# Hyena projection: the third projection's short convolution in two column parts

## The chip, the cores and the metric

One NeuronCore of one Trainium2 chip runs the whole layer in one launch. The metric is the device time of one execution in microseconds, as the median of several runs. Engines are called PE (TensorE), ACT (ScalarE), VectorE (DVE in the rows), POOL (GpSimd) and SP (SyncE, which here only issues DMAs).

## The reference

One layer of a diffusion trunk: adaLN modulation, a mixer (Hyena branch and retention branch, gated and merged), then an expert-choice mixture of experts. The change touches only the start of the Hyena branch: the normalised tokens h (2048 latent, 128 context, 1024 channels) are projected to three groups of 512 channels, each passes a centred depthwise convolution of width 3, and the product of the first two goes into a long convolution by FFT.

```python
def short_conv(x, w, b):
    xp = jnp.pad(x, ((0, 0), (pad, pad), (0, 0)))
    y = b
    for j in range(SHORT_CONV):
        y = y + xp[:, j:j + L] * w[j]
    return y
...
z = short_conv(proj[..., :3 * D_HYENA], p["hy_conv_w"], p["hy_conv_b"])
v, x1, x2 = jnp.split(z, 3, axis=-1)
u = v * x1
y = bidir_long_conv(u, h_fwd, h_bwd) + u * p["hy_bias"]
return y * x2
```

## The kernel before, in words

The kernel is a row of stages (phases), each a block with one hand-written program for each engine, and each with its own buffers and semaphores. A stage's SP program ends with waits for all stores of the stage; the next stage's loads come behind them.

The stage of the change is `phase_hyena_in` (from L1098). It keeps all tokens in SBUF, channels on partitions, split in a high and a low part. The loops are: 4 rounds i of 128 channels (CB), in each 3 projections m, in each 5 column blocks b of 436 tokens (the last 432; NB = 5, `COLUMNS`). A column block is 24 matmuls (8 slices of channels, three each: L71 to L73) into one of four PSUM banks pz. ACT copies each finished block into z, a row of 2180 columns with zero pads at both ends and between latent and context tokens (`columns`, L1280 to L1289). When all five blocks of a projection are in z, ACT computes the centre tap and the bias into c in one instruction of 2178 columns (L1316), and VectorE adds the two outer taps in two more (`convolve`, L1345 to L1352). z is one buffer for all: the first z copy of the next projection waits until the second outer tap is done (L1284).

Projections 0 and 1 go into c slots 0 and 1, and VectorE multiplies them to u (L1375, L1378). Projection 2 goes into slot 0 again, and SP stores it as x2 (L1191, in the last round L1197).

u is transformed in nine steps k, put between the products by the table `LATER` (L1149): steps 0 to 4 of round i stand in projection 2 after its half blocks 5 to 9, steps 5 to 8 in the next round's projection 0, and in the last round directly behind the last product. Step k on PE is `turn(k)`, two transposes into pt (L1222; step 8, the context tokens, is one, L1218), and then `stage(k - 1)`, four matmuls into ps (L1230). VectorE copies each turned tile (`turned`, L1335 to L1343; the last into uc, L1339). ACT copies each stage's result to us (`spectrum`, L1274 to L1278). The step takes turns on single buffers:

```python
def stage(i, g):
    pe.wait_ge(VT.sem, VT.at(i, f"T{g}"))
    pe.wait_ge(AS.sem, AS.at(i, f"S{g - 1}") if g else AS.at(i - 1, f"S{GR - 1}"))
```

So stage g waits for turned copy g and for spectrum g - 1; `turn(g)` waits for turned copy g - 2. Turned copy g waits for stage g - 2.

Each engine works strictly in its program's order, which is written out by hand. In projection 2, ACT does: z copy of block b, spectrum k - 1 of the step that stands there; after block 4 the tap, then spectrum 3; in the last round spectra 4 to 7 behind it. VectorE does in projection 2: turned copies 0 to 4, in the last round also 5 to 8, and then `convolve(i, 2)`. SP does in a round: four spectrum stores, the next weights (L1169), the x2 store (L1191), four more spectrum stores, the store of uc (L1195); in the last round the x2 store (L1197) stands behind all of these. Then SP waits for the x2, uctx and uspec stores.

The next stage (`phase_middle`) begins with SP's loads from L1486 on; its first matmuls (L1574) need the first loaded pair.

## Time and profile before

| | us |
|---|---|
| three runs | 3418.08, 3420.57, 3425.08 |
| median | 3420.57 |
| the profiled execution, its own time | 3417.76 |
| its span (first to last instruction) | 3415.5 |
| PE busy in it | 3189.0 (93%) |
| VectorE busy | 1602.9 (47%) |
| ACT busy | 1269.8 (37%) |
| mean granted clock of TensorE | 0.963 |

The span is 2.3 us shorter than the time of the same execution. All times of rows are from the start of this span. The stage of the change lies between about 595 and 939 us of it. In a timeline row the number in square brackets is the idle time of the engine before it, with what ended it; a granted clock of 1.00 is 2.4 GHz and 0.50 is 1.2 GHz. Matmuls overlap, so the time given for one is longer than their spacing.

### The profile page before, as it was taken

Reading aid. Unit: us, or ns where it says so; the run is one execution under the profiler, and the core shown is the slowest. Engines: PE = TensorE matmul, PEld = TensorE weight load, DVE = VectorE, ACT = ScalarE, POOL = GpSimd, SP = SyncE. Lnnn points to the kernel's source line nnn. Section 1 sums busy time; section 2 is a strip of 40 time slices with the busy share of each in tenths; the row PEclk is TensorE's granted clock in tenths of the full one; section 3 lists DMA queues with packets and bytes.
Section 4 is the critical chain, followed back from the end, with each engine's and each line's share of the span. In section 5 each row is a group of like instructions: output and inputs, shape, how many; then the busy total and the mean of one; then the engine's idle time right before and its main releaser. Section 6 shows DMA issues by size and latency. Waiting matters only on the chain. (4 is left out here: it accounts for less than half of the span.)

```text
span 3415.5 us, 51856 instructions
## 1 busy us (share of the span) xinstructions
PE 3189.0 (93%) x19543; PEld 2717.1 (80%) x19543; DVE 1602.9 (47%) x2955; ACT 1269.8 (37%) x1953; POOL 375.8 (11%) x358
## 2 busy tenths in 40 slices
PE   7899998999889699999989975999999999999996
PEld 2488887899745689989987764898888888899995
DVE  5423322433246442333225557555555555565556
ACT  4743442422243031222114542444444443444435
POOL 1011111000034100000000002111111111111122
PEclk9899999999999799999999986999999999999998
DMA  8633333322199761432115443555555555555557
GB/s 332 243 120 111 105 107 100 134 67 71 58 363 353 247 193 58 129 99 88 69 51 201 158 163 130 185 191 184 187 179 183 175 175 175 180 198 195 192 207 274
DMA packets 282678, 565.68 MB, mean 166 GB/s; under 512 B 23464, under 2 KB 162472, under 8 KB 278329
## 3 DMA queue, kind: packets, MB, share of 16 engines
q1 hardware_dynamic: 258063, 503.84, 42.7%
q0 software_dynamic: 15456, 54.88, 5.4%
q10 hardware_dynamic: 8976, 4.46, 0.4%
q8 instruction: 123, 2.02, 0.2%
q14 instruction: 60, 0.49, 0.0%
HBM read 434.45 MB, written 128.64 MB: 165 GB/s over the span
## 5 line engine op out<-in xcount | busy, mean ns | idle before, releaser
L71 PE MATMUL experts_bank<-experts_xT_high,experts_w_high_gu 128*128 128x272 f32 x2048 | 598.0, 292 | 6.2 <-DVE experts_w_low_gu L3032 5.5
L73 PE MATMUL experts_bank<-experts_xT_high,experts_w_low_gu 128*128 128x272 f32 x2048 | 591.9, 289 | 0.0
L72 PE MATMUL experts_bank<-experts_xT_low,experts_w_high_gu 128*128 128x272 f32 x2048 | 589.6, 288 | 0.0
L71 PEld LDWEIGHTS experts_bank<-experts_xT_high,experts_w_high_gu 128*128 128x128 f32 x2048 | 385.9, 188 | 19.5 <-issue 12.3
L72 PEld LDWEIGHTS experts_bank<-experts_xT_low,experts_w_high_gu 128*128 128x128 f32 x2048 | 387.1, 189 | 3.9
L73 PEld LDWEIGHTS experts_bank<-experts_xT_high,experts_w_low_gu 128*128 128x128 f32 x2048 | 386.0, 188 | 0.0
L3032 DVE TENSOR_TENSOR experts_w_low_gu<-experts_w_raw_gu,experts_w_high_gu 128x1024 fp32r<-128x1024 f32 x256 | 302.6, 1218 | 12.5 <-ACT experts_w_high_gu L2828 12.5
L2828 ACT ACTIVATE experts_w_high_gu<-experts_w_raw_gu 128x1024 fp32r<-128x1024 f32 x256 | 257.1, 1047 | 14.5 <-DMA experts_w_raw_gu<-in_w_stream 14.5
L71 PE MATMUL merge_pg<-merge_hT_high,merge_w_gates_high 128*128 128x436 f32 (+1 forms) x640 | 232.1, 363 | 12.0 <-DVE merge_hT_low L2097 12.0
L72 PE MATMUL merge_pg<-merge_hT_low,merge_w_gates_high 128*128 128x436 f32 (+1 forms) x640 | 231.3, 361 | 0.0
L73 PE MATMUL merge_pg<-merge_hT_high,merge_w_gates_low 128*128 128x436 f32 (+1 forms) x640 | 230.9, 361 | 0.0
L71 PE MATMUL experts_bank<-experts_w_high_d,experts_hid_high 128*128 128x512 f32 x512 | 209.7, 410 | 6.3 <-DVE experts_hid_low L3107 6.3
L72 PE MATMUL experts_bank<-experts_w_low_d,experts_hid_high 128*128 128x512 f32 x512 | 203.7, 398 | 0.0
L73 PE MATMUL experts_bank<-experts_w_high_d,experts_hid_low 128*128 128x512 f32 x512 | 202.2, 395 | 0.0
L71 PE MATMUL hyin_pz<-hyin_hT_high,hyin_w_high 128*128 128x436 f32 (+1 forms) x480 | 176.6, 368 | 16.1 <-DVE hyin_hT_low L1358 16.1
L3101 DVE TENSOR_TENSOR experts_full<-experts_bank,experts_act_g 128x256 f32<-128x256 f32 x128 | 54.4, 425 | 286.1 <-issue 143.9
L2071 ACT ACTIVATE merge_gate<-merge_pg 128x436 f32<-128x436 f32 (+1 forms) x80 | 41.4, 532 | 363.8 <-PE merge_pg L73 363.7
L73 PE MATMUL hyin_pz<-hyin_hT_high,hyin_w_low 128*128 128x436 f32 (+1 forms) x480 | 173.3, 361 | 0.0
L72 PE MATMUL hyin_pz<-hyin_hT_low,hyin_w_high 128*128 128x436 f32 (+1 forms) x480 | 173.1, 361 | 0.0
L3170 POOL TENSOR_TENSOR experts_spare<-experts_spare 128x1 f32<-128x1 f32 x46 | 51.3, 1127 | 1034.6 <-DVE experts_ye L3133 874.2
L2882 ACT ACTIVATE experts_hid_high<-experts_full 128x256 fp32r<-128x256 f32 x128 | 53.6, 419 | 283.5 <-DVE experts_full L3101 281.8
L2873 ACT ACTIVATE experts_act_g<-experts_bank 128x272 f32<-128x272 f32 x128 | 50.9, 398 | 289.1 <-PE experts_bank L73 286.8
(395 smaller groups left out, 6586.5 us busy)
## 6 DMA issues: line engine op xcount, KB each, us to landing
experts_w_raw_gu<-in_w_stream SPq DMA_DIRECT2D x256, 512.0 KB
experts_w_raw_d<-in_w_stream SPq DMA_DIRECT2D x128, 512.0 KB, 6.7
filters_wm<-in_w_mod SPq DMA_DIRECT2D x12, 2048.0 KB, 11.9
merge_hT<-scratch_hT SPq DMA_DIRECT2D x32, 436.0 KB, 7.3
scratch_h<-out_row SPq DMA_DIRECT2D x17, 520.0 KB, 3.0
x_early<-in_xs SPq DMA_DIRECT2D x17, 512.0 KB, 5.4
scratch_hT<-tokens_hT SPq DMA_DIRECT2D x17, 512.0 KB, 4.2
scratch_qkT<-tokens_qkT SPq DMA_DIRECT2D x17, 512.0 KB, 2.8
```

What stands on the lines that cost most here:

```text
L71: pe.matmul(out, lhs[0], rhs[0], start=start, stop=False)
L72: pe.matmul(out, lhs[0], rhs[1], start=False, stop=False)
L73: return pe.matmul(out, lhs[1], rhs[0], start=False, stop=stop)
L2071: act.activation(gate[:, c % 2, j, 0:n], pg[:, c % 2, j, 0:n], ACT.Sigmoid)\
L2828: act.activation(wh[kind][:, n % RINGS[kind], :], raw[kind][:, r, :], ACT.Copy).then_inc(*AW.inc(name))
L2873: act.activation(act_g[:], pg[:, 0:SLOTS], ACT.Silu).then_inc(*AG.inc(f"g{f}"))
L2882: act.activation(hh[:, f % 2, :], full[:, f % 2, :], ACT.Copy).then_inc(*AH.inc(f"h{f}"))
L3032: v.tensor_tensor(wl[kind][:, w, :], raw[kind][:, n % STAGES[kind], :], wh[kind][:, w, :].bitcast(F32), ALU.subtract).then_inc(*VW.inc(name))
L3101: v.tensor_tensor(full[:, f % 2, :], pu[:, 0:CAP], act_g[:, 0:CAP], ALU.mult).then_inc(*VG.inc(f"m{f}"))
L3170: g.tensor_tensor(spare[:, column:column + 1], spare[:, 0:1], spare[:, 0:1], ALU.add)\
```

## The change

The convolution of projection 2 is cut at column 1744 of z, where the last column block begins (`EDGE`): part "2" is columns 1 to 1743, part "3" the remaining 435. ACT computes the centre tap of part "2" directly behind the z copy of block 3, ahead of the spectrum that stands there, and the tap of part "3" where the whole tap stood. VectorE puts the first outer tap of part "2" behind turned copy 2 and the second behind turned copy 3. The outer taps of part "3" stand behind copy 4, in the last round behind copy 7 and ahead of copy 8. The waits for the finished convolution (SP's two x2 stores and ACT's first z copy of the next round) are on the new step b3. Projections 0 and 1 keep one part each. The instructions per round rise from 9 to 12 for the three convolutions; what is computed is the same. The order of SP and PE is not changed.

```diff
--- before.py
+++ after.py
@@ -1142,9 +1142,11 @@
         turns, stages = [f"T{g}" for g in range(GR)] + ["TC"], [f"S{g}" for g in range(GR)]
         PZ = counted("pe_z", sum(zs, []))
         PT, PS = counted("pe_turn", turns), counted("pe_stage", stages)
-        AZ = counted("act_z", sum([zs[m] + [f"c{m}"] for m in range(3)], []))
+        AZ = counted("act_z", sum([zs[m] + [f"c{m}"] for m in range(2)], []) + zs[2][:NB - 1] + ["c2", zs[2][NB - 1], "c3"])
+        EDGE = COLUMNS[NB - 1][0]
+        SPAN = {"0": (1, ZW - 1), "1": (1, ZW - 1), "2": (1, EDGE), "3": (EDGE, ZW - 1)}
         AS = counted("act_stage", stages)
-        VC = counted("dve_conv", ["a0", "b0", "a1", "b1", "ul", "u", "a2", "b2"])
+        VC = counted("dve_conv", ["a0", "b0", "a1", "b1", "ul", "u", "a2", "b2", "a3", "b3"])
         VT = counted("dve_turn", turns)
         LATER = {(2, 5 + k): k for k in range(5)} | {(0, 4 + k): 5 + k for k in range(4)}
 
@@ -1187,13 +1189,13 @@
                         store_stage(i, g)
                     if i + 1 < CB:
                         weights(i + 1, 1)
-                        sp.wait_ge(VC.sem, VC.at(i, "b2"))
+                        sp.wait_ge(VC.sem, VC.at(i, "b3"))
                         sp.dma_start(d["x2"][i], c[:, 0, 1:ZW - 1]).then_inc(xst, 16)
                     for g in range(4, GR):
                         store_stage(i, g)
                     sp.wait_ge(VT.sem, VT.at(i, "TC"))
                     sp.dma_start(d["uctx"][:, P * i:P * i + P], uc[:]).then_inc(cst, 16)
-                sp.wait_ge(VC.sem, VC.at(CB - 1, "b2"))
+                sp.wait_ge(VC.sem, VC.at(CB - 1, "b3"))
                 sp.dma_start(d["x2"][CB - 1], c[:, 0, 1:ZW - 1]).then_inc(xst, 16)
                 retire(sp, s)
                 sp.wait_ge(xst, 16 * CB + HAD)
@@ -1281,12 +1283,23 @@
                     at, n = COLUMNS[b]
                     act.wait_ge(PZ.sem, PZ.at(i, zs[m][b]))
                     if b == 0:
-                        act.wait_ge(VC.sem, VC.at(i, f"b{m - 1}") if m else VC.at(i - 1, "b2"))
+                        act.wait_ge(VC.sem, VC.at(i, f"b{m - 1}") if m else VC.at(i - 1, "b3"))
                     lat = min(n, LAT - at)
                     mm = act.activation(z[:, place_of(at):place_of(at) + lat], pz[:, bank(i, m, b), 0:lat], ACT.Copy)
                     if lat < n:
                         mm = act.activation(z[:, place_of(LAT):place_of(LAT) + n - lat], pz[:, bank(i, m, b), lat:n], ACT.Copy)
                     mm.then_inc(*AZ.inc(zs[m][b]))
+
+                def middle_tap(i, m, name, last):
+                    lo, hi = SPAN[name]
+                    act.wait_ge(AZ.sem, AZ.at(i, last))
+                    if m == 0:
+                        act.wait_ge(xst, i * 16 + HAD)
+                        act.wait_ge(h_dve, len(PIECES))
+                    else:
+                        act.wait_ge(VC.sem, VC.at(i - 1, "u") if m == 1 else VC.at(i, "u"))
+                    act.activation(c[:, m % 2, lo:hi], z[:, lo:hi], ACT.Identity,
+                                   bias=conv[:, i:i + 1, m, 3], scale=conv[:, i:i + 1, m, 1]).then_inc(*AZ.inc(f"c{name}"))
 
                 split(0, 0)
                 for m in range(len(PIECES)):
@@ -1304,17 +1317,12 @@
                             for half in range(2):
                                 if half:
                                     columns(i, m, b)
+                                    if (m, b) == (2, NB - 2):
+                                        middle_tap(i, 2, "2", zs[2][b])
                                 k = LATER.get((m, 2 * b + half))
                                 if k and (m == 2 or i) and (m, b, half) != (2, NB - 1, 1):
                                     spectrum(i if m == 2 else i - 1, k - 1)
-                        act.wait_ge(AZ.sem, AZ.at(i, zs[m][NB - 1]))
-                        if m == 0:
-                            act.wait_ge(xst, i * 16 + HAD)
-                            act.wait_ge(h_dve, len(PIECES))
-                        else:
-                            act.wait_ge(VC.sem, VC.at(i - 1, "u") if m == 1 else VC.at(i, "u"))
-                        act.activation(c[:, m % 2, 1:ZW - 1], z[:, 1:ZW - 1], ACT.Identity,
-                                       bias=conv[:, i:i + 1, m, 3], scale=conv[:, i:i + 1, m, 1]).then_inc(*AZ.inc(f"c{m}"))
+                        middle_tap(i, m, "3" if m == 2 else str(m), zs[m][NB - 1])
                     spectrum(i, 3)
                 for g in range(4, GR):
                     spectrum(CB - 1, g)
@@ -1342,14 +1350,19 @@
                     v.wait_ge(PS.sem, PS.at(i, f"S{g - 2}") if g >= 2 else PS.at(i - 1, f"S{g + GR - 2}"))
                     v.tensor_copy(ut[:, g % 2, :], pt[:, g % 2, 0:256]).then_inc(*VT.inc(f"T{g}"))
 
-                def convolve(i, m):
-                    v.wait_ge(AZ.sem, AZ.at(i, f"c{m}"))
-                    for step, (tap, off) in (("a", (0, 0)), ("b", (2, 2))):
-                        if step == "b":
-                            v.wait_ge(VC.sem, VC.at(i, f"a{m}"))
-                        v.scalar_tensor_tensor(c[:, m % 2, 1:ZW - 1], z[:, off:off + ZW - 2],
-                                               conv[:, i:i + 1, m, tap], c[:, m % 2, 1:ZW - 1],
-                                               ALU.mult, ALU.add).then_inc(*VC.inc(f"{step}{m}"))
+                def outer_tap(i, m, name, step):
+                    lo, hi = SPAN[name]
+                    tap = {"a": 0, "b": 2}[step]
+                    if step == "a":
+                        v.wait_ge(AZ.sem, AZ.at(i, f"c{name}"))
+                    else:
+                        v.wait_ge(VC.sem, VC.at(i, f"a{name}"))
+                    v.scalar_tensor_tensor(c[:, m % 2, lo:hi], z[:, lo - 1 + tap:hi - 1 + tap], conv[:, i:i + 1, m, tap],
+                                           c[:, m % 2, lo:hi], ALU.mult, ALU.add).then_inc(*VC.inc(f"{step}{name}"))
+
+                def convolve(i, m, name):
+                    outer_tap(i, m, name, "a")
+                    outer_tap(i, m, name, "b")
 
                 split(0, 0)
                 for m in range(len(PIECES)):
@@ -1366,9 +1379,9 @@
                     if i:
                         for k in range(5, GR + 1):
                             turned(i - 1, k)
-                    convolve(i, 0)
+                    convolve(i, 0, "0")
                     split(i, 2)
-                    convolve(i, 1)
+                    convolve(i, 1, "1")
                     v.wait_ge(VC.sem, VC.at(i, "b1"))
                     by_n2 = lambda m: c[:, m, 1:1 + LAT].rearrange("p (a b) -> p b a", b=N2)
                     v.wait_ge(PT.sem, PT.at(i - 1, "TC"))
@@ -1379,12 +1392,18 @@
                      .then_inc(*VC.inc("u"))
                     if i + 1 < CB:
                         split(i + 1, 0)
-                    for k in range(5):
+                    for k in range(3):
                         turned(i, k)
+                    outer_tap(i, 2, "2", "a")
+                    turned(i, 3)
+                    outer_tap(i, 2, "2", "b")
+                    turned(i, 4)
                     if i + 1 == CB:
-                        for k in range(5, GR + 1):
+                        for k in range(5, GR):
                             turned(i, k)
-                    convolve(i, 2)
+                    convolve(i, 2, "3")
+                    if i + 1 == CB:
+                        turned(i, GR)
 
 
 def phase_middle(nc, d, s):
```

## Rows read from the trace of the kernel before

**Rows 1.** Table of stretches: engines' busy us (instructions), clock, DMA share, GB/s.
```profile
625.00:920.00 295.00, 295.00 (x1520) 267.46 (x1519) 97.76 (x73) 82.05 (x119) 0.00 (x0) 1.00 0.18 54
...
938.70:955.00 16.30, 7.71 (x22) 3.88 (x24) 4.60 (x13) 5.54 (x13) 2.49 (x2) 0.50 0.96 341
960.00:1000.00 40.00, 39.77 (x214) 20.09 (x215) 21.36 (x62) 17.83 (x33) 17.78 (x16) 1.00 1.03 364
2032.00:2110.00 78.00, 25.57 (x399) 21.75 (x400) 60.16 (x322) 8.86 (x15) 20.36 (x54) 0.51 0.36 123
```

**Rows 2.** PE's timeline, last block and tail: start us, us, line; idle before.
```profile
916.86 0.70 PE L1230 MATMUL hyin_ps<-hyin_ut,hyin_f1u 64*128 64x256 f32 x4
...
920.27 0.70 PE L1230 MATMUL hyin_ps<-hyin_ut,hyin_f1u 64*128 64x256 f32 x4
...
923.61 0.70 PE L1230 MATMUL hyin_ps<-hyin_ut,hyin_f1u 64*128 64x256 f32 x4 [2.27 <-ACT hyin_us L1277]
...
925.09 1.23 PE L1230 MATMUL hyin_ps<-hyin_ut,hyin_f1u 64*128 64x256 f32 x4 [0.23 <-ACT hyin_us L1277]
...
927.10 1.22 PE L1230 MATMUL hyin_ps<-hyin_ut,hyin_f1u 64*128 64x256 f32 x4 [0.16 <-ACT hyin_us L1277]
...
942.62 2.08 PE L1574 MATMUL middle_bank<-middle_ks,middle_tg 64*128 64x512 f32 x4 [12.30 <-DMA middle_tg<-in_tg]
```

**Rows 3.** ACT's timeline, same stretch.
```profile
913.34 0.54 ACT L1286 ACTIVATE hyin_z<-hyin_pz 128x436 f32<-128x436 f32 x1 [1.97 <-PE hyin_pz L73]
914.20 0.60 ACT L1277 ACTIVATE hyin_us<-hyin_ps 128x512 f32<-128x512 f32 x1 [0.33 <-PE hyin_ps L1230]
...
920.78 2.20 ACT L1316 ACTIVATE hyin_c<-hyin_z,hyin_conv 128x2178 f32<-128x2178 f32 x1
922.89 0.57 ACT L1277 ACTIVATE hyin_us<-hyin_ps 128x512 f32<-128x512 f32 x1
...
930.36 0.60 ACT L1277 ACTIVATE hyin_us<-hyin_ps 128x512 f32<-128x512 f32 x1 [1.41 <-PE hyin_ps L1230]
```

**Rows 4.** VectorE's timeline, same stretch.
```profile
916.97 0.42 DVE L1343 COPY hyin_ut<-hyin_pt 128x256 f32<-128x256 f32 x1 [2.98 <-PE hyin_pt L1222]
920.38 0.42 DVE L1343 COPY hyin_ut<-hyin_pt 128x256 f32<-128x256 f32 x1 [2.98 <-PE hyin_pt L1222]
...
928.97 5.00 DVE L1350 SCALAR_TENSOR_TENSOR hyin_c<-hyin_z,hyin_conv,hyin_c 128x2178 f32<-128x2178 f32 x2
```

**Rows 5.** SP's timeline: after round 0's products, and the end of the stage.
```profile
685.77 0.51 SPq L1169 DMA_DIRECT2D hyin_w_hy<-in_w_hy  x1
689.93 0.33 SPq L1191 DMA_DIRECT2D scratch_x<-hyin_c  x1
...
931.39 0.51 SPq L1195 DMA_DIRECT2D scratch_uctx<-hyin_uc  x1
934.00 0.33 SPq L1197 DMA_DIRECT2D scratch_x<-hyin_c  x1
938.77 0.32 SPq L1486 DMA_DIRECT2D middle_ks<-scratch_kspec  x1
```

**Rows 6.** SP's own waits from 931 to 943 us.
```profile
SPq L1160 <- DMA scratch_x<-hyin_c: 2.2, 1, 2.2
```

**Rows 7.** DMA issues, 933.5 to 935 us: count, KB, us to landing.
```profile
scratch_x<-hyin_c SPq DMA_DIRECT2D x1, 1089.0 KB, 4.0
```

**Rows 8.** Groups by form, 600 to 925 us, VectorE then ACT: count, busy, mean ns.
```profile
L1350 DVE SCALAR_TENSOR_TENSOR hyin_c<-hyin_z,hyin_conv,hyin_c 128x2178 f32<-128x2178 f32 x22 | 54.7, 2488 | 108.6 <-ACT hyin_c L1316 108.2
...
L1358 DVE TENSOR_TENSOR hyin_hT_low<-hyin_c,hyin_hT_high 128x1744 fp32r<-128x1744 f32 x4 | 7.9, 1975 | 2.5 <-ACT hyin_hT_high L1295 2.5
...
L1316 ACT ACTIVATE hyin_c<-hyin_z,hyin_conv 128x2178 f32<-128x2178 f32 x12 | 26.5, 2212 | 0.4
L1286 ACT ACTIVATE hyin_z<-hyin_pz 128x436 f32<-128x436 f32 x48 | 25.3, 536 | 114.2 <-PE hyin_pz L73 79.7 <-DVE hyin_c L1350 34.5
...
L1295 ACT ACTIVATE hyin_hT_high<-hyin_c 128x1744 fp32r<-128x1744 f32 x4 | 6.6, 1661 | 3.1 <-DMA hyin_c<-scratch_hT 3.1
```

## Prediction

> **What bounds the kernel now.** I read the table of stretches first, then PE's, ACT's, VectorE's and SP's timelines around the end of the projection stage. From 625 to 920 us PE is busy in all of its 295 us, at a granted clock of 1.00 [rows 1]. The four rounds of 360 products are PE-bound; VectorE is busy for 98 us and ACT for 82, and nothing that either does there costs time unless PE comes to wait for it. So the rounds proper can't get faster. What this edit can reach is the end: after the last product (about 920.9) PE has only the rest of the transforms, and the next stage's first matmul stands at 942.62 [rows 2], 21.7 us later. The next stage starts with loads, and those start at 938.77 [rows 5], when SP's closing waits are over. The last one that it waits for is the store of the third projection, issued at 934.00 [rows 5] and landed 4.0 us later [rows 7], at 938.0; the queue's own waits name it too, with 2.2 us [rows 6]. So the chain is: last product, ACT's centre tap, VectorE's two outer taps, the store, its landing, the next stage.
>
> In that chain the taps do not start when ACT is done. ACT's tap ran 920.78 to 922.98 [rows 3], but VectorE starts its pair at 928.97 [rows 4], because its program order puts the turned copies 5 to 8 ahead of it, and these wait for PE. PE is slow there because each stage needs the spectrum before it out of the one ps buffer: stage 4 waited 2.27 us, until 923.61 [rows 2], for spectrum 3, which ACT did only at 922.89, behind the 2.21 us tap [rows 3]. Then stages 5 and 6 follow at 925.09 and 927.10 [rows 2], and spectrum 7 comes at 930.36 [rows 3].
>
> **The change part by part.**
>
> *The last part's tap on ACT.* 2178 columns take 2.212 us [rows 8]. 435 columns take 0.44 by proportion, the lower bound. The upper bound is 0.67: the 436-column copy takes 0.536, and the tap is dearer than a copy by 2.212 less 1.661 x 2178/1744 = 0.14 [rows 8]. I take 0.60. The next instruction starts 0.10 before the end, as at 922.89 against 922.98, so spectrum 3 starts at 920.78 + 0.50 = 921.3 instead of 922.89; its input, stage 3, is ready at 920.27 + 0.70 = 920.97 [rows 2]. That is 1.55 us, and stage 4 goes from 923.61 to 922.05.
>
> *The rest of the transforms.* Stage 4 to 5 was 1.48 us, 5 to 6 was 2.01, the four matmuls of a stage 0.70 before and 1.23 after [rows 2]: the clock fell from its upper level (2.4 GHz) to its lower (1.2 GHz) between them. With stage 5 at 923.5, where the clock had not yet fallen, one more link costs 1.48: stage 6 at 925.0 (2.1 earlier), and the rest moves by 2.1. If the links are all slow, the move is 1.55 - 0.5 = 1.0; if all fast, 2.6. I take 2.1, since the fall was seen only after 923.61.
>
> *VectorE's order at the very end.* The two taps of 2178 columns (2.488 us each [rows 8]) ran after the last copy, until 933.97 [rows 4]. Now two taps of 435 columns run ahead of copy 8. By proportion 0.50 each; as the nearest small row, the 256-column copy of 0.42 [rows 4] and 179 columns at 1.14 ns more, 0.63. The pair takes 1.0 to 1.3 us and sits in the wait that VectorE has for PE's last transpose anyway, so I cost it at nothing; if that wait is gone, copy 8 is up to 1 us late, and behind it stands only the small uctx store. The Trainium skill (VectorE: DVE Perf Modes, the section on the TRN2 errata) says that such an instruction pays a fixed latency that small tiles pay again, (N+151)/0.96 ns, which would speak against the split: 0.61 us for each of these, an estimate. By that the pair is 1.2 us instead of 1.0, and the sum is the same.
>
> *SP.* Its order is kept: spectrum stores, uctx, x2. The uctx store was issued at 931.39 and took 0.51 [rows 5]; it follows spectrum 7, so it moves by 2.1, to 929.3. The x2 store no longer waits for VectorE (done at about 927) and follows at 929.3 + 0.51 + 0.05 = 929.9, against 934.00: 4.1 us. It now goes out behind 256 + 64 KB still in flight, at 1089 KB in 4.0 us [rows 7]: nothing, to 0.7 us (320 KB, less the head start of 0.5). I take 0.2. Net **3.9 us**; between its bounds 2.6 (slow links, 0.5 of contention) and 4.9 (fast links, cheapest tap).
>
> *The first part, beside the last block, four times.* ACT now puts a tap of 1743 columns between the copy of block 3 (913.34 to 913.88) and spectrum 1 (914.20 [rows 3]). By proportion 1.77, at most the whole tap's 2.21. Spectrum 1 then starts at 915.6 to 916.0 and ends by 916.6; PE wants it at 916.86 for stage 2 [rows 2], after 0.15 for the signal: slack 0.1 to 0.5 us. Cost: nothing; each tenth beyond costs PE a tenth, four times. On VectorE the first tap (1.99 by proportion, 1.975 in the row of 1744 columns [rows 8]) starts at about 915.7 and puts copy 3 from 916.97 to 917.7 [rows 4]; PE needs it at 920.27 [rows 2]. The second ends at about 920.1, ahead of copy 4 at 920.38. Nothing again, with 2.6 us and some 0.3 us of cover; were copy 4 late by half a microsecond, stage 4 (922.05) still would not see it. The other three rounds repeat this spacing.
>
> *Between rounds.* The x2 store of rounds 0 to 2 is now ready at about 684.3 instead of 689.93, right behind the weights load that stood at 685.77 [rows 5], which itself moves up 1.5 us. The two share the queue, so the weights land at the old time or up to 2 us later. What waits is ACT's weight split, and behind it the first z copies; PE needs the first bank again only four column blocks on, some 19 us of work, and the weights a projection later. Nothing.
>
> *After.* The next stage's first 16 us move 341 GB/s at a DMA share of 0.96 [rows 1]: it begins with transfers, so an earlier start moves them whole. The stages are closed by waits of this kind, so 3.9 us should stay to the end.
>
> **Sum.** The profiled execution took 3417.76 us (span 3415.5): less 3.9 gives 3413.9. It lies 2.8 under the median of the three runs, 3420.57, so the median should be **3416.7**. 0.2% is 6.8 us, about what can be told from no change here.
>
> **The rivals.**
> A (forecast, 0.55): as above, gain 2.6 to 4.9, 3415.7 to 3418.0.
> B (0.20): the change does only half: the transforms do not come earlier (say spectrum 3 is held by something else), or x2 is not the last landing once it is early, and the wait for the stores passes to uspec and uctx. Then x2 goes out at 931.94 at best, gain 2.1, or less: 3418.5 to 3420.6. For it: the waits' attribution is by the last arrival, so the second latest isn't shown. Against: stage 4's 2.27 us wait is for ACT by name.
> C (0.17): the clock helps. PE starts the next stage at half clock (0.50 from 938.7 to 955 [rows 1]), and 12.4 us of its work, from 942.62, run so. Each microsecond of it less gives back up to 0.5, so 6.2 at the very most. A shorter idle gap could bring 3 to 6 on top of 3.9: 3410.5 to 3413.7. For it: PE is busy 39.8 of 40 us from 960 on. Against: the gap shrinks only from about 12 to 10 us, and the transfers bound the start. The Trainium skill (TensorE: Matmul & The Clock Gate, the section on what is happening) says that the throttled state is the default and activity releases it; by that alone this gap stays cold, and C gains nothing.
> D (0.08), slower: the same stretch of half clock comes out longer, as from 2032 to 2110, where it was 0.51 over 78 us [rows 1]. Each microsecond costs 0.5: from 8 us more the gain is gone, from 21.4 us more the kernel is over 0.2% slower, 3427.5 and up. Against: from 960 to 1000 the clock was 1.00 with PE dense. 0.05 for that end, 0.03 short of it.
>
> **How the numbers follow.** Faster by over 0.2% is C, 0.17; slower is D's far end, 0.05; the rest, 0.78, is within. The range takes A, B and the upper edge of C, widened by a microsecond for a median of runs that lie 7 us apart: 3412.5 to 3421.5.
>
> **What would show it.** Right: ACT's small tap at 0.44 to 0.67; stage 4 with a wait of about 0.6 instead of 2.27; the x2 store within 0.1 of the uctx store's end, and the next stage's loads 3.9 earlier; PE busy in all of the 295 us. Wrong: PE waits at stage 2 for ACT (the tap over about 2.2 us); copy 4 late; the next stage's loads still at 938 with another store named as last; or its half-clock stretch changed by more than a few microseconds.

## The result, and the profile after

The changed kernel takes 3414.58 us in the median of 20 runs, the kernel before 3420.6 in 20 runs: ratio 0.9983, 95% interval [0.9976, 0.9989], so 6.0 us less, where 3.9 was forecast. Repeated in two more comparisons the same pair gave 0.9983 [0.9972, 0.9993] (medians 3416.59 and 3420.55) and 0.9988 [0.9979, 0.9997] (3416.42 and 3420.4). It is a little faster, by 4 to 6 us, which is under the 6.8 us of the forecast's bound. How much is not known better than that: the interval of the first comparison is 3.8 to 8.2 us, and in the second the medians lie 4.0 us apart while the ratio stands for 5.8.

The profiled execution took 3414.78 us (span 3412.6). Its projection stage starts 3.1 us earlier than in the profile before, which has nothing to do with the edit, so all times have to be read from a mark inside the stage. I use stage 3, at 920.27 before [rows 2] and at 917.14 here.

PE's timeline of the changed kernel (start, us, line; in brackets the idle time before). It answers to [rows 2].

```profile
913.73 0.70 PE L1232 MATMUL hyin_ps<-hyin_ut,hyin_f1u 64*128 64x256 f32 x4
...
917.14 0.70 PE L1232 MATMUL hyin_ps<-hyin_ut,hyin_f1u 64*128 64x256 f32 x4
...
919.03 0.70 PE L1232 MATMUL hyin_ps<-hyin_ut,hyin_f1u 64*128 64x256 f32 x4 [0.82 <-ACT hyin_us L1279]
...
920.51 0.70 PE L1232 MATMUL hyin_ps<-hyin_ut,hyin_f1u 64*128 64x256 f32 x4 [0.41 <-ACT hyin_us L1279]
...
923.50 0.70 PE L1232 MATMUL hyin_ps<-hyin_ut,hyin_f1u 64*128 64x256 f32 x4 [0.53 <-ACT hyin_us L1279]
```

Stage 4 comes 1.89 us after stage 3, against 3.34; it still waits for ACT, but 0.82 us instead of 2.27. The four matmuls of a stage take 0.70 in all of them, so the clock stays at its upper level to the end of the transforms, and the links are all of about 1.49 us.

ACT's timeline. It answers to [rows 3].

```profile
910.21 0.54 ACT L1288 ACTIVATE hyin_z<-hyin_pz 128x436 f32<-128x436 f32 x1 [1.97 <-PE hyin_pz L73]
910.78 1.85 ACT L1301 ACTIVATE hyin_c<-hyin_z,hyin_conv 128x1743 f32<-128x1743 f32 x1
912.53 0.58 ACT L1279 ACTIVATE hyin_us<-hyin_ps 128x512 f32<-128x512 f32 x1
...
917.65 0.75 ACT L1301 ACTIVATE hyin_c<-hyin_z,hyin_conv 128x435 f32<-128x435 f32 x1
918.31 0.58 ACT L1279 ACTIVATE hyin_us<-hyin_ps 128x512 f32<-128x512 f32 x1
...
924.25 0.60 ACT L1279 ACTIVATE hyin_us<-hyin_ps 128x512 f32<-128x512 f32 x1 [0.89 <-PE hyin_ps L1232]
```

The early tap (1.85) stands between the z copy and spectrum 1; the spectrum ends at 913.11, and PE's stage 2 starts at 913.73. The small tap takes 0.75, and spectrum 3 starts 1.17 us after stage 3, against 2.62.

VectorE's timeline. It answers to [rows 4].

```profile
912.66 2.03 DVE L1360 SCALAR_TENSOR_TENSOR hyin_c<-hyin_z,hyin_conv,hyin_c 128x1743 f32<-128x1743 f32 x1 [1.81 <-ACT hyin_c L1301]
914.61 0.41 DVE L1351 COPY hyin_ut<-hyin_pt 128x256 f32<-128x256 f32 x1
...
917.25 0.42 DVE L1351 COPY hyin_ut<-hyin_pt 128x256 f32<-128x256 f32 x1 [0.28 <-PE hyin_pt L1224]
...
921.96 1.37 DVE L1360 SCALAR_TENSOR_TENSOR hyin_c<-hyin_z,hyin_conv,hyin_c 128x435 f32<-128x435 f32 x2
923.25 0.28 DVE L1347 COPY hyin_uc<-hyin_pt 128x128 f32<-128x128 f32 x1
```

Copy 3 (914.61) is behind the first tap, 0.77 us later than its matmuls allow; copy 4 (917.25) is not delayed. The two small taps stand between copies 7 and 8.

SP's timeline, then its own waits from 920 to 938 us, then the landing of the two last stores. They answer to [rows 5], [rows 6] and [rows 7].

```profile
925.27 1.23 SPq L1197 DMA_DIRECT2D scratch_uctx<-hyin_uc  x1
926.55 0.43 SPq L1199 DMA_DIRECT2D scratch_x<-hyin_c  x1
931.90 0.32 SPq L1505 DMA_DIRECT2D middle_ks<-scratch_kspec  x1
```

```profile
SPq L1162 <- DMA scratch_x<-hyin_c: 2.6, 1, 2.6
```

```profile
scratch_x<-hyin_c SPq DMA_DIRECT2D x1, 1089.0 KB, 4.6
scratch_uctx<-hyin_uc SPq DMA_DIRECT2D x1, 64.0 KB, 3.3
```

From stage 3 to the x2 store it is now 9.41 us, against 13.73. The landing takes longer, 4.6 us instead of 4.0, and from the store to the next stage's first load it is 5.35 instead of 4.77. So that load comes 14.76 us after stage 3 instead of 18.50: 3.74 us of the gain. Before the mark nothing has changed: PE is busy in 294.2 of the 295 us from 625 to 920, which here already take in the wait of stage 4 at 919.03.

The groups by form, VectorE and ACT, 600 to 940 us. They answer to [rows 8].

```profile
L1360 DVE SCALAR_TENSOR_TENSOR hyin_c<-hyin_z,hyin_conv,hyin_c 128x1743 f32<-128x1743 f32 x8 | 16.2, 2029 | 7.2 <-ACT hyin_c L1301 7.2
...
L1360 DVE SCALAR_TENSOR_TENSOR hyin_c<-hyin_z,hyin_conv,hyin_c 128x435 f32<-128x435 f32 x8 | 5.4, 671 | 2.4 <-ACT hyin_c L1301 2.3
```

```profile
L1301 ACT ACTIVATE hyin_c<-hyin_z,hyin_conv 128x1743 f32<-128x1743 f32 x4 | 7.4, 1849 | 0.1
...
L1301 ACT ACTIVATE hyin_c<-hyin_z,hyin_conv 128x435 f32<-128x435 f32 x4 | 3.0, 752 | 0.1
```

### The profile page after: what moved, and what is told of

It reads as the page before. It is cut to its first block and busy times, and to the rows that moved or that the text cites. A ratio compares the mean times of both kernels' runs of the same rounds, so it can differ in the third digit from the quotient of the medians.

```text
span 3412.6 us, 51872 instructions
## 1 busy us (share of the span) xinstructions
PE 3185.5 (93%) x19543; PEld 2715.2 (80%) x19543; DVE 1602.8 (47%) x2963; ACT 1271.5 (37%) x1957; POOL 377.2 (11%) x358
## 5 line engine op out<-in xcount | busy, mean ns | idle before, releaser
L73 PE MATMUL experts_bank<-experts_xT_high,experts_w_low_gu 128*128 128x272 f32 x2048 | 591.8, 289 | 0.0
L71 PEld LDWEIGHTS experts_bank<-experts_xT_high,experts_w_high_gu 128*128 128x128 f32 x2048 | 385.8, 188 | 19.4 <-issue 12.3
L3051 DVE TENSOR_TENSOR experts_w_low_gu<-experts_w_raw_gu,experts_w_high_gu 128x1024 fp32r<-128x1024 f32 x256 | 302.2, 1215 | 12.5 <-ACT experts_w_high_gu L2847 12.5
L71 PE MATMUL merge_pg<-merge_hT_high,merge_w_gates_high 128*128 128x436 f32 (+1 forms) x640 | 232.7, 364 | 12.7 <-DVE merge_hT_low L2116 12.7
```

Of the source, the lines that this page charges most:

```text
L71: pe.matmul(out, lhs[0], rhs[0], start=start, stop=False)
L73: return pe.matmul(out, lhs[1], rhs[0], start=False, stop=stop)
L3051: v.tensor_tensor(wl[kind][:, w, :], raw[kind][:, n % STAGES[kind], :], wh[kind][:, w, :].bitcast(F32), ALU.subtract).then_inc(*VW.inc(name))
```

## The experiments

Two numbers are compared throughout, taken from each profile: from the last product to the issue of the x2 store, and to the next stage's first load. The mark for the last product is the first weight load of the last slice of the last column block (PEld is PE's weight load). The rows before and with the change:

```profile
919.17 0.19 PEld L71 LDWEIGHTS hyin_pz<-hyin_hT_high,hyin_w_high 128*128 128x128 f32 x1
```

```profile
916.04 0.19 PEld L71 LDWEIGHTS hyin_pz<-hyin_hT_high,hyin_w_high 128*128 128x128 f32 x1
```

(The prediction puts the last product at 920.9, which is where stage 3 ends, behind it. No term of its sum uses that.) Before: 14.8 and 19.6. Change: 10.5 and 15.9. For `best` and `two_stores`, which store x2 twice, the first number is that of the second store.

| kernel | to x2 store | to next load | median, before beside it | ratio, 95% |
|---|---|---|---|---|
| again_before | 15.2 | 20.0 | 3419.98, 3420.55 | 1.0004 [0.9995, 1.0013] |
| again_before_2 | 13.6 | 18.5 | 3419.61, 3420.4 | 1.0001 [0.9992, 1.0009] |
| again_after | 12.1 | 17.1 | 3416.59, 3420.55 | 0.9983 [0.9972, 0.9993] |
| again_after_2 | 9.9 | 15.3 | 3416.42, 3420.4 | 0.9988 [0.9979, 0.9997] |
| taps_late | 12.6 | 17.4 | 3416.26, 3420.55 | 0.9989 [0.9980, 0.9999] |
| act_long | 13.1 | 18.5 | 3418.31, 3419.51 | 0.9995 [0.9987, 1.0004] |
| whole_between | 12.7 | 17.8 | 3417.06, 3419.51 | 0.9998 [0.9988, 1.0008] |
| last_only | 9.8 | 15.2 | 3416.43, 3420.4 | 0.9988 [0.9979, 0.9997] |
| wide_us | 10.1 | 15.5 | 3417.01, 3419.51 | 0.9988 [0.9979, 0.9996] |
| two_stores | 9.4 | 14.3 | 3415.01, 3420.55 | 0.9981 [0.9972, 0.9990] |
| best | 7.9 | 13.8 | 3413.57, 3419.51 | 0.9982 [0.9974, 0.9991] |

### The same two kernels again

No edit. The stretch of the edit gave 3.7 us, the runs 6.0; is the rest elsewhere, or spread?

> The kernel before, unchanged, once more. Theory 1 (the whole effect of the change lies between the last product and the next stage's first load, 19.6 us in the first profile of before and 15.9 in that of the change): this run gives 19.5 to 19.7 us there again, and a ratio within 0.1% of 1. Theory 2 (part of the measured 6.0 us comes from somewhere else in the kernel, since this stretch gives only 3.7): the stages behind differ between the two kernels by more than they differ between two profiles of one. Theory 3 (the missing 2.3 us is spread of the runs): stage lengths elsewhere move by 1 to 3 us between two profiles of this same kernel.

> The changed kernel, unchanged, once more. Theory 1: last product to next stage's first load 15.8 to 16.0 us, and 3.5 to 4 us faster than before. Theory 2: 6 us faster again, with stages behind the projection shorter than in both profiles of before. Theory 3: anything from 3.5 to 6 us, and the stages behind within the spread of before's two profiles.

> The kernel before, a third profile. Theory 1 and 3: last product to the next stage's first load 19.6 to 20.0 us again; first load of the projection stage anywhere from 592 to 595 us, since nothing above it differs. If it stands at 594 or more in all profiles of before and at 592 to 593 in those of the change, something above the edit differs as well.

> The changed kernel, a third profile. Last product to next load 15.5 to 16.0 where all spectra are on time, 17 where one waits for its us buffer; 3.5 to 6 us under before. The stretch alone gives 2.9 to 4.5; if the runs again show 5 to 6, about 2 us stay unexplained by it.

All four expectations of the stretch missed, by 0.2 to 1.1 us. Before gave 18.5 to 20.0 us to the next load, the change 15.3 to 17.1; the means of three are 19.4 and 16.1, 3.3 us apart. Two things move it. In the kernel before it is the clock. This is PE's timeline of again_before and then of again_before_2:

```profile
921.95 1.06 PE L1230 MATMUL hyin_ps<-hyin_ut,hyin_f1u 64*128 64x256 f32 x4 [2.27 <-ACT hyin_us L1277]
...
923.79 1.23 PE L1230 MATMUL hyin_ps<-hyin_ut,hyin_f1u 64*128 64x256 f32 x4 [0.16 <-ACT hyin_us L1277]
```

```profile
919.64 0.70 PE L1230 MATMUL hyin_ps<-hyin_ut,hyin_f1u 64*128 64x256 f32 x4 [2.27 <-ACT hyin_us L1277]
...
921.12 0.70 PE L1230 MATMUL hyin_ps<-hyin_ut,hyin_f1u 64*128 64x256 f32 x4 [0.41 <-ACT hyin_us L1277]
```

In the first the stages fall to 1.2 GHz (1.23 us for the four matmuls, and for the next two too) and the later links take 2.0 us; in the second all stay at 2.4 GHz (0.70) and take 1.5. It is the same program. So the half-clock tail that the forecast took from its one profile is not always there; where it is not, the change can save only 3.2 us (18.5 against 15.3).

In the changed kernel it is a new wait. ACT's timeline of again_after, and under it the DMA issue of 922.8 to 923.6 us, the store of spectrum 4, with its time to landing:

```profile
922.30 0.60 ACT L1279 ACTIVATE hyin_us<-hyin_ps 128x512 f32<-128x512 f32 x1 [0.88 <-PE hyin_ps L1232]
...
927.06 0.60 ACT L1279 ACTIVATE hyin_us<-hyin_ps 128x512 f32<-128x512 f32 x1 [2.67 <-DMA scratch_uspec<-hyin_us]
```

```profile
scratch_uspec<-hyin_us SPq DMA_DIRECT2D x1, 256.0 KB, 4.1
```

Spectrum 6 uses the same us buffer as spectrum 4, and its store landed after 4.1 us instead of the usual 2.3. At half clock there were 4.0 us between the starts of spectra 4 and 6, at full clock there are 3.0, of which 2.4 are left for the store. Why the store landed late is a question of its own, taken up in the last section. (The kernel before comes to the same spacing where its clock stays up, as in again_before_2.) ACT waits 2.67 us, and the last stage falls to half clock behind it. This execution took 3419.75 us, the second longest of its eleven, whose median is 3416.59; so one such profile does not say how often the wait comes.

The stages behind the edit do not get shorter: from the next stage's first load to the span's end it is 2476.7, 2480.2 and 2480.8 us in the three profiles of before, and 2480.7, 2481.8 and 2481.3 in those of the change. They move by up to 4 us within one kernel, which is as much as the whole gain, and the projection stage's first load of weights stands anywhere from 592.2 to 594.9 in before and from 591.8 to 594.1 in the change. From that load to the last product it is 324.3, 324.3 and 323.1 us in before, 324.2, 324.5 and 324.4 in the change. So the 2 us by which the first comparison exceeds the stretch are not found in any place; the third comparison gives 4.0 us, near the stretch, but the ratio of the second 5.8. I take the excess for spread; it is not shown where it comes from.

### Two halves: the taps, and the transforms' chain

taps_late puts VectorE's taps of the last round back to the end.

```diff
+                    late = i + 1 == CB
...
-                    outer_tap(i, 2, "2", "a")
+                    if not late:
+                        outer_tap(i, 2, "2", "a")
...
-                    if i + 1 == CB:
-                        for k in range(5, GR):
+                    if late:
+                        for k in range(5, GR + 1):
                             turned(i, k)
+                        convolve(i, 2, "2")
                     convolve(i, 2, "3")
-                    if i + 1 == CB:
-                        turned(i, GR)
```

> The changed kernel, but in the last round VectorE's four outer taps stand behind the last turned copy again. ACT's order stays. If the gain has two halves, the transforms' chain (ACT's short tap) and the taps out of the end: the chain stays (spectrum 7 still about 2.3 us earlier against the last product), and the x2 store waits for four taps of 2.03, 2.02 and twice 0.67 us, which end some 5.4 - 0.4 us after the last copy starts: store about 11.9 us after the last product's weight load against 10.5 in the change and 14.8 before. So it keeps 2.9 and loses 1.4 of the 4.3 us. Rival: the taps are the larger part and this is back within 1 us of before.

act_long puts the time of the early tap back on ACT, ahead of spectrum 3; what it computes is not used.

```diff
                         middle_tap(i, m, "3" if m == 2 else str(m), zs[m][NB - 1])
+                        if (i, m) == (CB - 1, 2):
+                            act.activation(c[:, 1, 1:1744], z[:, 1:1744], ACT.Identity,
+                                           bias=conv[:, i:i + 1, m, 3], scale=conv[:, i:i + 1, m, 1])
```

> The changed kernel with one more tap of 1743 columns on ACT (into the unused second slot of c; its result is not used) between the last part's tap and spectrum 3 of the last round: the change's effect on the transforms' chain is undone, VectorE's early taps stay. Theory (two halves, 2.3 us from the chain with its clock and 2.1 from the taps): spectrum 3 starts 1.75 us later, about 3.9 us after the last product, stages 5 to 7 fall to half clock as before, the x2 store goes out at about 12.7 to 13.0 us against 10.5, and the time is 2.3 us over the change's. Rival: the chain does not matter as long as the taps are out of the end, and the store stays under 11.5.

taps_late: VectorE's timeline, then SP's.

```profile
922.15 5.39 DVE L1360 SCALAR_TENSOR_TENSOR hyin_c<-hyin_z,hyin_conv,hyin_c 128x1743 f32<-128x1743 f32 x4
```

```profile
924.21 0.51 SPq L1197 DMA_DIRECT2D scratch_uctx<-hyin_uc  x1
927.57 0.33 SPq L1199 DMA_DIRECT2D scratch_x<-hyin_c  x1
```

The transforms are as early as in the change, but the store waits 2.8 us for 5.39 us of taps: 12.6. The 11.9 expected was a slip of the sum: the last product starts at 915.0, the last copy 7.0 us later, and the taps end 5.6 after that. act_long: PE's timeline.

```profile
920.72 0.80 PE L1232 MATMUL hyin_ps<-hyin_ut,hyin_f1u 64*128 64x256 f32 x4 [2.55 <-ACT hyin_us L1279]
...
922.30 1.22 PE L1232 MATMUL hyin_ps<-hyin_ut,hyin_f1u 64*128 64x256 f32 x4 [0.16 <-ACT hyin_us L1279]
```

Here the taps are out of the end, but stage 4 waits 2.55 us again and the stages fall to half clock: 13.1, just above the 12.7 to 13.0 expected. The extra tap holds spectrum 3 back 0.28 us longer than before did (2.55 against 2.27), so 13.1 is a little too dear. Each half alone keeps about 2 us of the 4.3: 14.8 to 12.6 for the chain alone (with its clock, which stayed up in taps_late and fell in act_long and in before's first profile), 14.8 to 13.1 for the taps alone. Of the first half only a part is the chain itself: against again_before_2, whose clock stayed up too, the x2 store of taps_late is 1.0 us earlier (13.6 to 12.6). act_long can't be told from the kernel before by its runs (0.9995 [0.9987, 1.0004]), taps_late just can.

whole_between asks whether the second half needs the split at all. It is the kernel before, with VectorE's whole taps of the last round between the copies.

```diff
...
                     if i + 1 == CB:
-                        for k in range(5, GR + 1):
-                            turned(i, k)
-                    convolve(i, 2)
+                        turned(i, 5)
+                        convolve(i, 2, "a")
+                        turned(i, 6)
+                        convolve(i, 2, "b")
+                        turned(i, 7)
+                        turned(i, GR)
+                    else:
+                        convolve(i, 2)
```

> The kernel before without any split: one tap of 2178 columns on ACT and two on VectorE, but in the last round VectorE puts them between the turned copies (copy 5, first tap, copy 6, second tap, copies 7 and 8). Asks whether the split is needed for the second half. By the rows of before: the first tap runs from 922.98 to 925.4, copy 6 is 0.5 us late, the second tap to 928.4, copy 7 is 1.4 us late and stages 6 and 7 with it; spectrum 7 about 1.3 us later than before, then uctx and x2 at once: the x2 store 13.4 to 13.8 us after the last product against 14.8. So 1.0 to 1.4 us under before, under a third of what the change gives. Rival: the late copies cost as much as is gained, 14.5 or more.

VectorE's timeline, PE's stage 7 and ACT's spectrum 6 of whole_between.

```profile
922.42 2.49 DVE L1353 SCALAR_TENSOR_TENSOR hyin_c<-hyin_z,hyin_conv,hyin_c 128x2178 f32<-128x2178 f32 x1 [1.22 <-ACT hyin_c L1316]
924.82 0.42 DVE L1343 COPY hyin_ut<-hyin_pt 128x256 f32<-128x256 f32 x1
925.15 2.48 DVE L1353 SCALAR_TENSOR_TENSOR hyin_c<-hyin_z,hyin_conv,hyin_c 128x2178 f32<-128x2178 f32 x1
927.55 0.42 DVE L1343 COPY hyin_ut<-hyin_pt 128x256 f32<-128x256 f32 x1
```

```profile
928.50 1.23 PE L1230 MATMUL hyin_ps<-hyin_ut,hyin_f1u 64*128 64x256 f32 x4 [0.38 <-DVE hyin_uc L1339]
```

```profile
927.75 0.60 ACT L1277 ACTIVATE hyin_us<-hyin_ps 128x512 f32<-128x512 f32 x1 [1.41 <-PE hyin_ps L1230]
```

12.7, better than expected. The expectation made stage 7 late by copy 7's delay; in fact copy 7 ends at 927.97, and stage 7 at 928.50 waits for spectrum 6, which ends at 928.35, 0.15 us ahead of it as at the other links. (The bracket names the copy into uc, which came last by the profile; by its program stage 7 waits only for copy 7 and spectrum 6.) The late copies are hidden by the slow chain. So the second half can be had by the order alone, at 17.8 us to the next load against 19.6 and 20.0 in the two profiles of before whose clock fell too; its runs do not tell it from before (0.9998 [0.9988, 1.0008]). The first half comes here by the split. Whether an order alone gives it too, with spectrum 3 ahead of the whole tap on ACT, was not run.

### The three rounds before the last

last_only keeps the new places in the last round alone; in rounds 0 to 2 both parts stand behind block 4, on ACT and on VectorE, with the waits renamed to fit. ACT's part of the edit:

```diff
-                                    if (m, b) == (2, NB - 2):
+                                    if (m, b) == (2, NB - 2) and i + 1 == CB:
                                         middle_tap(i, 2, "2", zs[2][b])
...
+                        if m == 2 and i + 1 < CB:
+                            middle_tap(i, 2, "2", "c2")
                         middle_tap(i, m, "3" if m == 2 else str(m), zs[m][NB - 1])
```

> The changed kernel, but in rounds 0 to 2 both parts of the third projection's convolution stand behind the last block, on ACT and on VectorE, as the whole one did; only the last round is as in the change. Theory 1 (all of the gain comes from the last round; the three rounds before it are PE-bound): same time as the change within 0.05%, 323.5 to 324.8 us from the stage's first load to its last product, 15.5 to 17.1 from there to the next stage's first load. Theory 2 (the 2 us by which the runs exceed the stretch come from the earlier rounds): 1.5 to 2.5 us slower than the change.

15.2 us to the next load, 324.2 from the stage's first load of weights to the last product (324.2 to 324.5 in the change, 323.1 to 324.3 before), and the ratio of again_after_2 beside it, 0.9988. The three rounds neither give nor cost anything beyond the 1.2 us by which this length moves within one kernel.

### What bounds the end now

wide_us takes the new wait away by another buffer, not by dropping the wait alone.

```diff
+        def spectrum_at(i, g):
+            if i + 1 == CB and g >= 4:
+                return c[:, 1, 512 * (g - 4):512 * (g - 3)].rearrange("p (q c) -> p q c", c=P)
+            return us[:, g % 2]
...
-                    act.wait_ge(ust[g % 2], 16 * (i * (GR // 2) + g // 2) + HAD)
+                    if i + 1 < CB or g < 4:
+                        act.wait_ge(ust[g % 2], 16 * (i * (GR // 2) + g // 2) + HAD)
```

> The changed kernel, with spectra 4 to 7 of the last round written into the free second slot of c (four places) instead of the two us buffers. In the second profile of the change spectrum 6 waited 2.67 us for the store of spectrum 4 (landed after 4.1 us instead of 2.3), and the x2 store went out 12.0 us after the last product instead of 10.5. Theory (the faster chain comes round to the us buffers before their stores have landed): here no spectrum waits for a DMA, the last stage is never at half clock, and the x2 store goes out at 10.2 to 10.5 us in any profile; the time is 0 to 1.5 us under the change's. Rival (the long landings are a disturbance that hits whatever stands there): a spectrum still comes late, or the x2 store's landing takes it over.

All spectra are on time and the store goes out at 10.1, but it goes out at 10.5 and 9.9 in two of three profiles of the change as well. Its ratio, 0.9988, is that of the third comparison of the change. In this profile the landing of spectrum 6's store took 3.9 us, and nobody waited for it: the long landing still comes, as the rival had it, and only the wait for it is gone. The change's profiles show that wait in one of three, so a gain of the median is not shown.

two_stores sends x2 in two parts (its edit, without the removed single store), best does the same with wide_us's places and with uctx ahead of the last spectrum store.

```diff
+                    if i + 1 == CB:
+                        sp.wait_ge(VC.sem, VC.at(i, "b2"))
+                        sp.dma_start(d["x2"][i, :, 0:EDGE - 1], c[:, 0, 1:EDGE]).then_inc(xst, 16)
                     for g in range(4, GR):
+                        if i + 1 == CB and g == GR - 1:
+                            sp.wait_ge(VC.sem, VC.at(i, "b3"))
+                            sp.dma_start(d["x2"][i, :, EDGE - 1:TOK + 2], c[:, 0, EDGE:ZW - 1]).then_inc(xst, 16)
                         store_stage(i, g)
```

> The changed kernel with the last x2 store in two: columns 1 to 1743 as soon as their taps are done, the other 435 as soon as theirs are, ahead of the last spectrum store. Theory 1 (the landing of the 1089 KB store is what the next stage waits for, 5.4 us from its issue to the first load): the last landing is then the 64 KB of uctx, issued about 8.7 to 9.2 us after the last product and landed 2.1 us later, so the first load comes 3 to 4 us earlier than in the change, and the kernel is 3 us faster than it. Rival: the spectrum and uctx stores land as late as x2 did (the queue is what is late, not the big store), and less than 1 us is gained.

> The same four places, the last x2 store in two as in two_stores, and the uctx store ahead of the last spectrum store. Theory: the last store is then spectrum 7's 256 KB, issued about 8.2 us after the last product and landed 2.3 to 3.4 us later, so the next stage's first load stands 11.3 to 12.5 us after the last product, against 15.9 and 17.1 in the change and 14.3 in two_stores; 3 to 4 us under the change, 7 to 9 under before. Rival: the early store of 871 KB delays the spectra's stores, and the load comes at 13.5 or later.

SP's timeline of best, then the wait that ends last in it.

```profile
924.40 1.28 SPq L1205 DMA_DIRECT2D scratch_x<-hyin_c  x1
...
926.22 0.45 SPq L1180 DMA_DIRECT2D scratch_uspec<-hyin_c  x1
930.36 0.32 SPq L1518 DMA_DIRECT2D middle_ks<-scratch_kspec  x1
```

```profile
SPq L1216 <- DMA scratch_uspec<-hyin_c: 1.5, 1, 1.5
```

The last landing is now a spectrum's, not x2's. two_stores comes to 14.3, 1.5 less than the change's first profile, where 3 to 4 were expected; spectrum 6 waited 2.51 us in it. best comes to 13.8, not 11.3 to 12.5. The last spectrum store goes out 9.7 us after the last product, where 8.2 was expected (even in the change spectrum 7 ends only 8.8 us after it, so the sum was short by 0.6; here the last stage ran at half clock as well, and the store ahead took 1.28 us to issue), and it lands after 3.3 us. Spectrum 4's store, issued 1.1 us behind the early store of 871 KB, landed after 5.5 us, and the next load came later than the rival's 13.5, so the rival has a part of it; how large a part is not shown. best is 5.9 us under before in the median, 0.9982 [0.9974, 0.9991], the fastest median of all kernels run here, 3.4 us under wide_us on the same chip. It beats both kernels in the stretch (13.8 against 16.1 and 19.4); over the change's own ratios it is not clear of their intervals.

## Why the prediction was right, and where it was not

The time lay in the range, and the difference under 0.2%, as held likeliest. Case A came by its mechanism: 3.7, and over three profiles 3.3 us in the stretch, inside its 2.6 to 4.9. The medians of the runs lie 4.0 us apart in two comparisons and 6.0, outside it, in the first, and that excess is not explained by any step. Of its steps:

- **What bounds.** Right. PE is busy through the rounds, and what effect the profiles show lies behind the last product (last_only, and 324.2 against 324.3 us up to it in the first pair of profiles).
- **The small tap on ACT**, taken as 0.60 with bounds of 0.44 and 0.67: mis-sized, 0.75. The upper bound was built from the 436-column copy and a proportional excess, but the excess of a tap over a copy is not in proportion: 2.212, 1.849 and 0.752 us for 2178, 1743 and 435 columns lie on a line of 0.84 ns a column with 0.39 us of fixed time. The Trainium skill (ScalarE: Activation LUTs, the section on what ACT_TABLE_LOAD costs) has 186 ns and 0.833 ns a column, with some 93 ns more for each operand of one value per partition; scale and bias are two such, which makes 734 ns for 435 columns, an estimate. The trace agrees within 3%. Spectrum 3 moved by 1.45 us instead of 1.55 (its own sum, 922.89 less 921.3, gives 1.6).
- **VectorE's taps**, taken as 0.50 to 0.63 and 1.99: they took 0.67 and 2.03, above the bound. From 2.029 us for 1743 columns and 0.671 for 435 there is a fixed part of 0.22 us beside 1.04 ns a column. The Trainium skill (VectorE: DVE Perf Modes, the section on the TRN2 errata) says that there is such a part; its formula, which is for a plain fp32 addition of two tensors, has 0.16 us, and the 0.61 estimated with it is nearer than the proportional 0.50. All of it was covered, except that copy 8 came 0.3 us late, behind which only the uctx store stands, as said.
- **The clock in the tail**, taken as one more link at full clock: all of them were, in this profile. Spectrum 7 came 2.98 us earlier, counted from stage 3, instead of 2.1. The clock's fall is not tied to the number of stages: again_before_2 shows the kernel before without it.
- **SP.** The x2 store moved by 4.32 against 4.1, and that it came so near is luck: the uctx store went out 0.9 us earlier than forecast, with spectrum 7, but to issue it took 1.23 us instead of the 0.51 taken, and the two errors nearly cancel. The contention was 0.6 us, against 0.2 taken and 0.7 as the bound (the range takes only 0.5 of it). Net 3.74 against 3.9.
- **The us buffers**, costed at nothing without a word: this was the miss. The text listed what each moved instruction waits for, but for the spectra it looked only at ps and not at the two us buffers, whose stores now have 1.0 us less to land before their place is used again. again_after shows the price, 2.67 us on ACT and about 2 us at the store (12.1 against 10.5 and 9.9), once in three profiles.
- **The first part, beside the last block.** Right: 0.47 us of slack for PE's stage 2 after the signal (0.1 to 0.5 was forecast), copy 3 0.77 us late, copy 4 on time.
- **Between rounds.** Right that it costs nothing. Counted from ACT's last z copy of round 0, the x2 store went out 5.1 us earlier, right behind the weights' load, and that load 1.5 us earlier; ACT's weight split came 0.9 us earlier. It is x2 that paid for the shared queue: its store of that round landed after 7.1 us, where it took 4.1 before, and nobody waited for it.

```profile
scratch_x<-hyin_c SPq DMA_DIRECT2D x1, 1089.0 KB, 7.1
hyin_w_hy<-in_w_hy SPq DMA_DIRECT2D x1, 512.0 KB, 4.9
```

- **Rivals.** B did not come: stage 4's wait for ACT shrank as said. C and D, the clock of the next stage's start, did not come either: the table of stretches shows the same 16.3 us at half clock behind its first load, in the change (rows below: stretch, then the same columns as [rows 1]) as in before, whose first load stood at 938.77 and whose clock was 0.50 until 955 [rows 1]. In again_before and again_after this stretch is broken: the clock rises some 8 us behind the first load, for about 3 us, and falls again for 7. That is one profile of each kernel, so it is not the change's.

```profile
931.90:948.20 16.30, 7.60 (x20) 3.81 (x22) 4.60 (x13) 5.54 (x13) 2.53 (x2) 0.50 0.96 341
948.70:960.00 11.30, 8.92 (x54) 5.10 (x52) 3.27 (x5) 3.21 (x6) 4.83 (x5) 1.00 1.06 379
```

## What to carry to other kernels

At the end of a stage, follow the chain to the last landing and ask of each engine in it what stands ahead of its instruction in program order; here an order alone was worth about 2 us in the profile, and a split with its clock the other 2. When a chain of small steps gets faster, look at every buffer that it turns in: here a store that had 3.4 us to land before its buffer's next use now has 2.4, and 2.3 is what it usually takes. And a gain of a thousandth is seen in a stretch counted from a mark inside the stage, over several profiles, better than in the time of the whole kernel, where other stages move by as much.

## What the runs showed of the hardware

The kernel before ran its last stages at 2.4 GHz in one profile and at 1.2 in two. Stores of 256 KB in rows of 512 bytes mostly land after 2.3 us, but some in the tail took 3.5 to 4.3. The spacing of the stores alone does not decide it. In again_before_2 and in taps_late the last five spectrum stores are 1.5 us apart and all land after 2.3 us. In act_long the store of spectrum 6 was issued 2.0 us behind that of spectrum 5, and landed after 4.0:

```profile
scratch_uspec<-hyin_us SPq DMA_DIRECT2D x1, 256.0 KB, 4.0
```

What the profiles divide by is VectorE's order. With one x2 store at the end, all six profiles with the small taps ahead of copy 8 have such a landing (spectrum 6's in the change, again_after_2, last_only, wide_us and act_long; spectrum 4's in again_after), and none of the five others has one (three of before, taps_late, whole_between). No run tests what ties the two, so the cause is open. Issuing a DMA behind such a store sometimes took longer, 1.23 us for uctx in the change's first profile, but 0.51 in last_only.
